# Expert outputs scattered to token order by POOL, with empty slots skipped, in an encoder layer with a mixture of experts

## The chip, the cores and the metric

The kernel runs on one core of a Trainium2 chip. The engines named here are TensorE (PE in the profile, with its weight loads as PEld), VectorE (DVE), ScalarE (ACT), GpSimd (POOL) and SyncE (SP, whose DMA queue appears as SPq). DMAs issued by SP and ScalarE go through the hardware queue q1, those issued by POOL through the software queue q0; all of them run on the same 16 DMA engines. The metric is device time in microseconds of one execution. "Span" is the time from the first to the last instruction that the hardware profiler saw in one profiled execution.

## What is computed

One layer of an encoder over 512 prompt tokens and 256 sample tokens, width 1024: a mixer (differential attention and dilated attention from one input projection) and then a hierarchical mixture of experts. The change touches only the second part:

```python
def hier_moe(h, w_group, w_router, w_exp_gate, w_exp_up, w_exp_down):
    t = h.reshape(B * S, D)
    gl = t @ w_group                       # 4 groups, the best one is taken
    gi = argmax(gl); gw = softmax(gl)[gi]
    esel = (t @ w_router)[gi]              # 4 experts in the group
    tv, ti = top_k(esel, 2)
    tw = softmax(tv) * gw                  # two weights per token
    for e in range(16):                    # SwiGLU experts, 1024 -> 256 -> 1024
        he = silu(t @ w_exp_gate[e]) * (t @ w_exp_up[e])
        out += dense_w[:, e] * (he @ w_exp_down[e])
# y = rmsnorm(x + hier_moe(rmsnorm(x)))
```

Each of the 768 tokens goes to two of 16 experts, so there are 1,536 routed rows. The data is 32-bit throughout; a product is made as three passes over a high and a low part of each operand (lines 881 to 883), so every weight matrix is first split into `e_hi` and `e_lo`.

## The kernel before

Everything lies on one core, in hand-written queues: each engine has its own list of instructions, ordered by semaphores. The expert part works on tiles of 128 slots. Slots are sorted by expert: every expert has at least one tile, and experts with over 128 rows get a further one, so the number of tiles is only known at run time (`loop_count`, a register). A slot without a row is an empty slot. Three tiles are written out, then a loop does two tiles a turn, then the last two are written out (`loops, 3` and `loops, 4`).

VectorE computes the slot of each routed row (`fl`, `slots_u`). TensorE multiplies two one-hot matrices to get `table_u`, the token number of each slot of each tile (0 for an empty slot); filler transposes (`spin`) fill its waits. For each tile `j` then:

- POOL, `gather(r, j)`: copies one column of `table_u` to `column`, waits for the copy, and issues an indirect DMA that gathers the 128 token rows from `h2_rows` in HBM into `xg`. It waits until TensorE has turned the tile two before.
- TensorE, `turn_rows`: transposes `xg`; `gate_up`: 48 matmuls of 512 columns; `down` of the tile before: 12; `turn_hidden`.
- ScalarE: the high parts (`e_hi`) of gate and up for the tile two ahead and of down for the next one.
- VectorE: the low parts `e_lo` of gate and up of the tile two ahead (a pair of subtractions on 2048 columns, line 1843; where the expert is the same as before, a pair of copies, line 1856), and the copy of the output of the tile before from PSUM to `y_sb` (`copy_y`, two buffers).
- POOL, `split_lo_part(r, j, 2)`: the low part of the down matrix, after ScalarE's high part (line 789, or 794 for a reused expert).
- SP: loads of the next weights into `e_raw`, and `store_y`, a plain 512 KB store of `y_sb` to `expert_rows` in slot order.

POOL's order in the loop is `gather(r, j + 2)`, `split_lo_part(r, j, 2)` for j = 3, 4. SP's is two loads, a store, a load.

The last tile is not stored: its outputs are added from SBUF by a one-hot product (`turn_last`, `sum_last`). After the loop SP loads the residual rows `x1` back, waits for the two last stores and releases POOL. POOL then issues twelve indirect gathers, two for each of the 6 token tiles, from `expert_rows` into `yg`; TensorE and VectorE add the two weighted outputs to `x1`, normalise and store. Rows of the last tile are redirected and their weights set to zero before (`s_redirect`).

Ahead of the loop SP fills 11 tiles of `expert_rows` (the slots beyond the first 16 tiles) with zeros.

Of the kernel before, what the change touches and what calls it, by code (L numbers as in the profile page):

```python
# [24 lines left out]
F32 = mybir.dt.float32  # L25
# [32 lines left out]
SET = 3  # L58
SEGMENTS = E + SET

SEC_DIFF, SEC_SAMPLE_DIFF, SEC_NEAR, SEC_SAMPLE_NEAR = 0, 1024, 1536, 2560
# [158 lines left out]
def build(nc, x_prompt, x_sample, rel_bias, norm_mix, w_in, lam_q1, lam_k1, lam_q2, lam_k2, subln_g,  # L220
# [6 lines left out]
    x1_dram = nc.dram_tensor("x1_rows", [T, D], F32)  # L227
    y_dram = nc.dram_tensor("expert_rows", [(E + OV_MAX) * P, D], F32)

    with ctx:  # L230
        def sem(name):
            return ctx.enter_context(nc.semaphore(name))
# [111 lines left out]
        table_u = at("table_u", [P, TILES_PAD], U32, A_S + 8576)  # L344
        column = at("column", [P, 2], U32, A_S + 8960)
        fl = at("fl", [P, 2, NT], F32, A_S + 8704)
# [4 lines left out]
        lg_parts = at("lg_parts", [P, 2, P], F32, A_S + 8992 + 4096)  # L351
        assert A_S + 8992 + 4096 + 1024 <= A_END

# [90 lines left out]
        s_table = sem("s_table")  # L444
        s_tab = sem("s_tab")
        s_regs = sem("s_regs")
        s_eraw = [[sem(f"s_eraw{c}_{i}") for i in range(2)] for c in range(3)]
# [19 lines left out]
        s_diag = sem("s_diag")  # L467
        s_redirect = sem("s_redirect")
        s_hotlast = sem("s_hotlast")
# [7 lines left out]
        s_fill = sem("s_fill")  # L477
        s_ystored = sem("s_ystored")
        s_gain3 = sem("s_gain3")
# [16 lines left out]
        wg_v = w_group[0].rearrange("(k p) g -> p k g", p=P)  # L496

        y_rows = y_dram.ap().rearrange("(n p) d -> n p d", p=P).rearrange("n p d -> p n d")

# [48 lines left out]
        def _(sp):  # L548
# [67 lines left out]

            def store_y(r, j):
                sp.wait_ge(s_y, r * 2 + (j + 1))
                sp.nop()
                sp.dma_start(y_rows[:, bass.ds(r * 2 + j, 1) if not isinstance(r, int) else slice(j, j + 1), :],  # L620
                             y_sb[:, j % 2:j % 2 + 1, :]).then_inc(s_yout[j % 2], 16)


            sp.wait_ge(s_main, MAIN_NO[("a", KD - 1)] + 1)
            for c in range(3):
# [3 lines left out]
            sp.wait_ge(s_gps, 2 + VEC_TILES + 1)  # L629
            sp.dma_start(y_dram.ap().rearrange("(n p) d -> p n d", p=P)[:, E:, :],  # L630
                         y_sb[:, 0, :].unsqueeze(1).broadcast_to([P, OV_MAX, D])).then_inc(s_fill, 16)

# [43 lines left out]

            store_y(loops, 0)
            load_tile(loops, 4, (2,))
            store_y(loops, 1)

# [22 lines left out]
        def _(gp):  # L703
# [72 lines left out]

# [20 lines left out]


            gp.wait_ge(s_tab, 1)
            for done in s_h2out:  # L800
# [18 lines left out]
            for t in range(NT):  # L819
                for k in (0, 1) if t in PRE_ADDED else (1, 0):  # L820
                    gp.indirect_dma_start(yg[:, t, k, :], None, y_dram.ap(),
                                          bass.IndirectOffsetOnAxis(ap=slots_u[:, 0, k, t:t + 1], axis=0)).then_inc(s_yg[t][k], 16)


        @block.tensor
        def _(pe):
# [344 lines left out]
            last.then_inc(s_table, 1)  # L1171
            spin(48)

# [42 lines left out]
            def down(r, j):  # L1216
# [3 lines left out]
                if late(r, j, 1):  # L1220
                    pe.wait_ge(s_y, r * 2 + j)
                hi, lo = e2(e_hi[par][2]), e2(e_lo[par][2])
                for cc in range(2):
# [83 lines left out]
        def _(act):  # L1307
# [302 lines left out]
            split_expert(loops, 4, (2,))  # L1610
            act.wait_ge(s_redirect, 1)
            for t in range(NT):
# [36 lines left out]
        def _(dve):  # L1649
# [338 lines left out]
            dve.wait_ge(s_table, 1)  # L1988
            dve.tensor_copy(table_u[:, :], main[1][:, 512:512 + TILES_PAD]).then_inc(s_tab, 1)

# [10 lines left out]
            dve.tensor_scalar(regs[:, 0, 0:1], regs[:, 0, 0:1], 2, None, ALU.subtract).then_inc(s_regs, 1)  # L2001

            def route_weights():
# [7 lines left out]
                rt(dve.tensor_tensor(wt[:, 1, :], wt[:, 0, :], value(5), ALU.mult))  # L2011

# [68 lines left out]
            rt(dve.tensor_scalar(within, relative, 0.0, None, ALU.is_ge))  # L2081
            rt_on(dve.tensor_tensor(weighed, within, wt[:, :, :], ALU.mult))
            rt(dve.scalar_tensor_tensor(fl[:, :, :], within, -float(P), fl[:, :, :], ALU.mult, ALU.add))
            rt_on(dve.tensor_tensor(wt[:, :, :], wt[:, :, :], weighed, ALU.subtract))
            rt_on(dve.tensor_tensor(late_f[:, 9, :], weighed[:, 0, :], weighed[:, 1, :], ALU.add))
            dve.tensor_copy(slots_u[:, 0, :, :], fl[:, :, :]).then_inc(s_redirect, 1)
            dve.wait_ge(s_rt, count[0])
# [113 lines left out]
```

## Time and profile before

| | |
|---|---|
| time, median of 3 runs | 894.85 us (892.72 to 894.9) |
| profiled execution: its time | 895.71 us |
| profiled execution: span | 893.9 us |
| TensorE busy | 862.2 us (96%) |
| VectorE busy | 459.8 us (51%) |
| ScalarE busy | 391.8 us (44%) |
| POOL busy | 189.0 us (21%) |
| DMA | 141.95 MB, mean 159 GB/s |
| granted TensorE clock, mean | 0.987 of full speed |

The shares are averages over the whole span. The expert tiles begin near 668 us and end near 864 us; POOL's 21% fall nearly all there. A row of a timeline gives the start and the duration of one instruction (or of several of one kind, as x2), and in square brackets how long its engine had been idle before and what ended that.

### The profile page before, as it was taken

To read this page: it belongs to the slowest core of one execution; us is meant where nothing else is said; L and a number is where in the kernel's file an instruction comes from. 1 tells how busy PE (TensorE), PEld (TensorE's weight loads), DVE (VectorE), ACT (ScalarE), POOL (GpSimd) and SP (SyncE) were. 2 spreads that over 40 slices of the span, in tenths; PEclk is the share of its full clock that TensorE was granted. 3 is DMA by queue.
4 is the path that set the end of the run, shared out by engine and by line. 5 is a ranking of instruction groups with operands and counts; after the bars stand their busy time and mean duration, and the time that the engine had idled before them with its cause. 6 is when DMAs were issued, how large, how long until landed. Compare 5 with 4: busy or idle time off the path is not lost.

```text
span 893.9 us, 13782 instructions
## 1 busy us (share of the span) xinstructions
PE 862.2 (96%) x5248; PEld 729.5 (82%) x5248; DVE 459.8 (51%) x762; ACT 391.8 (44%) x555; POOL 189.0 (21%) x140
## 2 busy tenths in 40 slices
PE   7999999999999999999999999999988999899995
PEld 7988888898788888888888878888777877688863
DVE  5511356455429642324231246613688877867737
ACT  5432444454432543333334112314535667767643
POOL 2010010000100001100100000400003778777651
PEclk8999999999999999999999999999989999999999
DMA  9333132222121313231220211793879999988777
GB/s 302 105 66 96 48 77 59 66 70 56 37 70 42 95 48 64 72 90 47 35 75 17 95 48 51 223 391 128 282 254 331 364 358 381 382 302 287 255 282 299
DMA packets 97459, 141.95 MB, mean 159 GB/s; under 512 B 4720, under 2 KB 75600, under 8 KB 97392
## 3 DMA queue, kind: packets, MB, share of 16 engines
q1 hardware_dynamic: 89200, 114.50, 37.9%
q0 software_dynamic: 8176, 26.46, 10.6%
q8 instruction: 37, 0.61, 0.3%
q10 hardware_dynamic: 32, 0.26, 0.3%
q14 instruction: 14, 0.11, 0.0%
HBM read 116.31 MB, written 24.90 MB: 158 GB/s over the span
## 4 chain that ended last, share of the span: by engine, by line
PE 79%; DVE 6%; DMA 5%; issue 3%; ACT 3%; SPq 2%; POOL 1%; POOLq 0%; ACTq 0%; DVEq 0%
PE main L881 21%; PE main L882 20%; PE main L883 20%; PE work L967 3%; PE work L937 2%; DMA xg<-h_rows,column 2%; PE main L1001 2%; PE work L984 2%; PE work L1187 1%; PE work L954 1%; DMA e_raw<-in_w_exp_down 1%; DMA x_in<-in_x_prompt 1%; SPq L620 1%; PE work L883 1%; PE work L881 1%
## 5 line engine op out<-in xcount | busy, mean ns | idle before, releaser
L881 PE MATMUL main<-ht_hi,w_hi 128*128 128x512 f32 (+1 forms) x576 | 198.3, 344 | 0.0
L882 PE MATMUL main<-ht_lo,w_hi 128*128 128x512 f32 (+1 forms) x576 | 194.1, 337 | 0.0
L883 PE MATMUL main<-ht_hi,w_lo 128*128 128x512 f32 (+1 forms) x576 | 193.9, 337 | 0.0
L1660 DVE TENSOR_TENSOR w_lo<-raw,w_hi 128x2048 fp32r<-128x2048 f32 x29 | 66.4, 2289 | 232.5 <-ACT w_hi L1317 232.5
L881 PEld LDWEIGHTS main<-ht_hi,w_hi 128*128 128x128 f32 x576 | 109.3, 190 | 18.1 <-issue 6.6
L883 PEld LDWEIGHTS main<-ht_hi,w_lo 128*128 128x128 f32 x576 | 109.2, 190 | 11.7
L882 PEld LDWEIGHTS main<-ht_lo,w_hi 128*128 128x128 f32 x576 | 109.4, 190 | 10.7
L729 POOL DMA_DIRECT2D bias<-bias_vectors x16 | 12.3, 766 | 401.8 <-DVE nmx L1726 175.4
L881 PE MATMUL main<-w_hi,ht_hi 128*128 128x256 f32 (+1 forms) x304 | 95.9, 315 | 0.0
L883 PE MATMUL main<-w_hi,ht_lo 128*128 128x256 f32 (+1 forms) x304 | 93.1, 306 | 0.0
L882 PE MATMUL main<-w_lo,ht_hi 128*128 128x256 f32 (+1 forms) x304 | 93.1, 306 | 0.0
L1843 DVE TENSOR_TENSOR e_lo<-e_raw,e_hi 128x2048 fp32r<-128x2048 f32 x32 | 73.4, 2329 | 18.7 <-ACT e_hi L1482 18.7
L1482 ACT ACTIVATE e_hi<-e_raw 128x2048 fp32r<-128x2048 f32 x38 | 71.4, 1910 | 18.9 <-DMA e_raw<-in_w_exp_down 7.9
L1317 ACT ACTIVATE w_hi<-raw 128x2048 fp32r<-128x2048 f32 x29 | 55.4, 1910 | 24.7 <-PE main L883 24.2
L881 PEld LDWEIGHTS main<-w_hi,ht_hi 128*128 128x128 f32 x304 | 58.3, 192 | 6.9 <-issue 3.9
L881 PE MATMUL main<-e_hi,xt_hi 128*128 128x512 f32 x152 | 61.9, 407 | 0.0
L883 PEld LDWEIGHTS main<-w_hi,ht_lo 128*128 128x128 f32 x304 | 58.2, 192 | 2.6
L882 PEld LDWEIGHTS main<-w_lo,ht_hi 128*128 128x128 f32 x304 | 58.3, 192 | 2.1
L882 PE MATMUL main<-e_lo,xt_hi 128*128 128x512 f32 x152 | 59.9, 394 | 0.0
L883 PE MATMUL main<-e_hi,xt_lo 128*128 128x512 f32 x152 | 59.8, 393 | 0.0
L1370 ACT ACTIVATE prob<-prob,nmx 128x512 f32<-128x512 f32 (+1 forms) x48 | 30.7, 641 | 40.6 <-DVE nmx L1719 40.6
L1407 ACT ACTIVATE blk<-main 128x768 f32<-128x768 f32 x16 | 13.0, 811 | 79.3 <-PE main L883 79.3
(319 smaller groups left out, 1575.5 us busy)
## 6 DMA issues: line engine op xcount, KB each, us to landing
e_raw<-in_w_exp_gate SPq DMA_DIRECT2D x16, 1024.0 KB, 8.8
e_raw<-in_w_exp_up SPq DMA_DIRECT2D x16, 1024.0 KB, 10.6
e_raw<-in_w_exp_down SPq DMA_DIRECT2D x16, 1024.0 KB, 8.3
raw<-in_w_in SPq DMA_DIRECT2D x30, 512.0 KB, 5.1
expert_rows<-y_sb SPq DMA_DIRECT2D x18, 512.0 KB, 8.3
raw<-in_w_in SPq DMA_DIRECT2D x8, 1024.0 KB, 5.4
expert_rows<-y_sb SPq DMA_DIRECT2D x1, 5632.0 KB, 22.8
raw<-in_w_out SPq DMA_DIRECT2D x4, 1024.0 KB, 6.3
```

The costliest lines, as they stand in the source:

```text
L881: pe.matmul(out, s_hi, m_hi, start=(first and i == 0), stop=False)
L882: pe.matmul(out, s_hi, m_lo, start=False, stop=False)
L883: last = pe.matmul(out, s_lo, m_hi, start=False, stop=(final and i == n - 1))
L937: last = pe.matmul(ps[:, at0:at0 + S], query_columns(blk[rows, DIFF_Q[h], :], t), blk[rows, DIFF_K[h], s0:s0 + S], start=True, stop=True)
L967: last = pe.transpose(ps[:, P * i:P * i + P], prob[:, u % 2, c:c + P], ident[:, :])
L984: last = pe.matmul(ps[:, 0:P], v, prob_t[:, u % 2, P * i:P * i + P], start=(i == 0), stop=(i == n - 1))
L1001: last = pe.matmul(ps[HD * x:HD * x + HD, :], v, prob_t[:, x, P * i:P * i + P], start=(i == 0), stop=(i == n - 1))
L1317: act.activation(w_hi[:, c % 2, :], raw[:, c % 2, :], ACT.Copy).then_inc(s_whi, 1)
L1370: last = act.activation(pr, pr, ACT.Exp, bias=nmx[:, i, c:c + 1], accum_out=den[:, i, c:c + 1])
L1482: act.activation(e_hi[par][c], e_raw[par][:, c, :], ACT.Copy).then_inc(s_ehi[c], 1)
L1660: dve.tensor_tensor(w_lo[:, c % 2, :], raw[:, c % 2, :], w_hi[:, c % 2, :], ALU.subtract).then_inc(s_wlo, 1)
L1843: dve.tensor_tensor(e_lo[par][c], e_raw[par][:, c, :], e_hi[par][c], ALU.subtract).then_inc(s_elo[c], 1)
```

## The change

The output rows of an expert tile are written to HBM in token order instead of slot order. A second table, `row_u`, gives for each slot the row `768 * k + token` (k is 0 for the best expert of the token, 1 for the second). POOL scatters `y_sb` by it, tile by tile, in its own loop, in place of SP's stores. Empty slots now hold an index above the bounds (1024 in `table_u`, 2048 and more in `row_u`) and are skipped by the bounds check, in the scatters and in the gathers of `h2_rows`. At the end SP loads `yg` by twelve plain DMAs, since the rows lie in order; the loads of `x1` for token tiles 4 and 5 are issued among these. The fill covers 12 tiles instead of 11. The redirect of the last tile's rows and weights goes away.

```diff
+NO_TOKEN = 1024
-    y_dram = nc.dram_tensor("expert_rows", [(E + OV_MAX) * P, D], F32)
+    y_dram = nc.dram_tensor("expert_rows", [2 * T, D], F32)
...
             def tile(r, j):
                 load_tile(r, j + 4, (0, 1))
-                store_y(r, j - 1)
                 load_tile(r, j + 3, (2,))
...
-            store_y(loops, 2)
-            load_x1(2)
-            store_y(loops, 3)
-            sp.wait_ge(s_yout[0], loops * 16 + 16 * 2)
-            sp.sem_inc(s_ystored, 1)
-            sp.wait_ge(s_yout[1], loops * 16 + 16 * 2)
-            sp.sem_inc(s_ystored, 1)
+            for done in s_yout:
+                sp.wait_ge(done, loops * 16 + 16 * 2)
+            sp.nop()
+            for t in range(NT):
+                if t == 3:
+                    load_x1(2)
+                for k in (0, 1) if t in PRE_ADDED else (1, 0):
+                    row = T * k + P * t
+                    sp.dma_start(yg[:, t, k, :], y_dram.ap()[row:row + P, :]).then_inc(s_yg[t][k], 16)
...
                 gp.indirect_dma_start(xg[:, j % 2, :], None, h2_dram.ap(),
-                                      bass.IndirectOffsetOnAxis(ap=ids, axis=0)).then_inc(s_xg[j % 2], 16)
+                                      bass.IndirectOffsetOnAxis(ap=ids, axis=0), bounds_check=T - 1,
+                                      oob_is_err=False).then_inc(s_xg[j % 2], 16)
...
+            def scatter_y(r, j):
+                if isinstance(r, int):
+                    ids = row_u[:, j:j + 1]
+                else:
+                    ids = column_y[:, j % 2:j % 2 + 1]
+                    if late(r, j, 3):
+                        gp.wait_ge(s_yout[j % 2], r * 16 + 16 * (j // 2))
+                    gp.tensor_copy(ids, row_u[:, bass.ds(r * 2 + j, 1)]).then_inc(s_column_y, 1)
+                    gp.wait_ge(s_column_y, r * 2 + j)
+                gp.wait_ge(s_y, r * 2 + (j + 1))
+                gp.sem_inc(s_scatters, 1)
+                gp.indirect_dma_start(y_dram.ap(), bass.IndirectOffsetOnAxis(ap=ids, axis=0), y_sb[:, j % 2, :], None,
+                                      bounds_check=2 * T - 1, oob_is_err=False).then_inc(s_yout[j % 2], 16)
...
             split_lo_part(0, 2, 2)
+            gp.wait_ge(s_rowtab, 1)
+            scatter_y(0, 0)
             with gp.Fori(0, loops) as r:
                 for j in (3, 4):
                     gather(r, j + 2)
                     split_lo_part(r, j, 2)
+                    scatter_y(r, j - 2)
             split_lo_part(loops, 3, 2)
+            scatter_y(loops, 1)
             split_lo_part(loops, 4, 2)
-            gp.wait_ge(s_redirect, 1)
-            gp.wait_ge(s_ystored, 2)
-            for t in range(NT):
-                for k in (0, 1) if t in PRE_ADDED else (1, 0):
-                    gp.indirect_dma_start(yg[:, t, k, :], None, y_dram.ap(), ...)
+            scatter_y(loops, 2)
+            scatter_y(loops, 3)
...
-            spin(48)
+            spin(8)
+            for i in range(2 * NT):
+                k, t = divmod(i, NT)
+                pe.wait_ge(s_hot_row, k + 1)
+                last = pe.matmul(main[1][:, 512 + TILES_PAD:512 + 2 * TILES_PAD], hot_slot[:, k, t, :], hot_tile[:, k, t, :],
+                                 start=(i == 0), stop=(i == 2 * NT - 1))
+            last.then_inc(s_rowtable, 1)
+            spin(26)
...
+            for k in range(2):
+                dve.tensor_scalar(hot_tile[:, k, :, :], hot_tile[:, k, :, :], 0.0, float(T * k - NO_TOKEN),
+                                  ALU.is_lt, ALU.mult).then_inc(s_hot_row, 1)
...
+            dve.wait_ge(s_rowtable, 1)
+            dve.tensor_copy(ids[:, :], main[1][:, 512:512 + TILES_PAD]).then_inc(s_rt, 1)
+            dve.scalar_tensor_tensor(row_u[:, :], main[1][:, 512 + TILES_PAD:512 + 2 * TILES_PAD], 2.0 * NO_TOKEN, ids[:, :],
+                                     ALU.add, ALU.add).then_inc(s_rowtab, 1)
```

## Rows read from the trace of the kernel before

**Rows 1.** Windows of three stretches: busy us by engine, clock, DMA share, GB/s.
```profile
700.00:782.00 82.00, 76.22 (x360) 62.33 (x359) 65.93 (x57) 58.13 (x50) 61.65 (x23) 0.97 1.05 375
782.00:850.00 68.00, 68.00 (x330) 57.06 (x329) 49.47 (x53) 46.84 (x42) 48.91 (x19) 0.98 0.82 283
600.00:620.00 20.00, 20.00 (x100) 16.49 (x98) 5.39 (x6) 10.36 (x19) 0.00 (x0) 1.00 0.38 156
```

**Rows 2.** Waits of TensorE from 660 on: total us, times, longest.
```profile
PE work L1187 <- DMA xg<-h_rows,column: 5.4, 3, 3.0
```

**Rows 3.** Timeline of POOL: start, us, operation, [idle before, releaser].
```profile
713.24 4.64 POOL L789 TENSOR_TENSOR e_lo0d<-e_raw,e_hi0d 128x2048 fp32r<-128x2048 f32 x1
717.80 2.28 POOL L771 COPY column<-table_u 128x1 uint32 x1
720.87 2.22 POOL L774 DMA_INDIRECT xg<-h_rows,column  x1 [0.79 <-POOL column L771]
723.11 4.62 POOL L789 TENSOR_TENSOR e_lo<-e_raw,e_hi 128x2048 fp32r<-128x2048 f32 x1
727.66 0.19 POOL L771 COPY column<-table_u 128x1 uint32 x1
728.63 0.96 POOL L774 DMA_INDIRECT xg<-h_rows,column  x1 [0.79 <-POOL column L771]
```

**Rows 4.** Timeline of VectorE, one operation before the loop and one in it.
```profile
674.94 3.03 DVE L2008 TENSOR_SCALAR r<-r 128x6 f32<-128x6 f32 x1
...
717.61 4.63 DVE L1843 TENSOR_TENSOR e_lo<-e_raw,e_hi 128x2048 fp32r<-128x2048 f32 x2 [1.46 <-ACT e_hi L1482]
```

**Rows 5.** Line 774: ns min/median/max, first to last start; landing in us.
```profile
L774 POOL DMA_INDIRECT xg<-h_rows,column x14: 965/2236/2818, 698.5 to 831.3; - x14
L774 POOL DMA_INDIRECT xg<-h_rows,table_u x5: 938/969/1441, 662.7 to 681.7; - x5
...
DMA to landing us min/median/max: 4.7/8.1/9.6
```

**Rows 6.** Waits of POOL, 702 to 850: total us, times, longest.
```profile
POOL e_lo0d L789 <- ACT e_hi0d L1482: 11.7, 6, 5.0
...
POOL e_lo L789 <- ACT e_hi L1482: 9.7, 4, 4.3
POOL e_lo L794 <- ACT e_hi L1495: 6.2, 3, 4.5
```

**Rows 7.** Timeline of POOL beside VectorE's copies of reused weights.
```profile
810.68 1.18 POOL L771 COPY column<-table_u 128x1 uint32 x1
```

**Rows 8.** Timeline around the end: POOL, SP's queue, POOL, TensorE twice.
```profile
851.36 5.29 POOL L789 TENSOR_TENSOR e_lo0d<-e_raw,e_hi0d 128x2048 fp32r<-128x2048 f32 x1 [3.40 <-ACT e_hi0d L1482]
...
854.79 0.34 SPq L620 DMA_DIRECT2D expert_rows<-y_sb  x1
...
861.08 0.97 POOL L821 DMA_INDIRECT yg<-expert_rows,slots_u  x1 [4.43 <-SPq L695]
...
865.53 1.96 PE L1283 MATMUL work<-yg,diag 128*128 128x512 f32 x4 [0.55 <-DMA yg<-expert_rows,slots_u]
...
876.42 1.88 PE L1283 MATMUL main<-yg,diag 128*128 128x512 f32 x4
```

**Rows 9.** Line 821, the output gathers: ns min/median/max.
```profile
L821 POOL DMA_INDIRECT yg<-expert_rows,slots_u x12: 933/937/1730, 861.1 to 875.6; - x12
```

**Rows 10.** Timeline of TensorE ahead of the first tile.
```profile
658.60 2.99 PE L1169 MATMUL main<-hot_tile,hot_slot 128*128 128x32 f32 x12 [2.48 <-DVE hot_tile L1984]
661.43 7.24 PE L1156 MATMUL work<-ident 128*128 128x128 f32 x48
```

**Rows 11.** DMA issues of the page: the fill, KB, us to landing.
```profile
expert_rows<-y_sb SPq DMA_DIRECT2D x1, 5632.0 KB, 22.8
```

**Rows 12.** DMA issues: final stores, KB each, us to landing.
```profile
y_prompt<-x SPq DMA_DIRECT2D x4, 512.0 KB, 3.1
```

**Rows 13.** Line 771, POOL's copies of indices: ns min/median/max.
```profile
L771 POOL COPY column<-table_u x14: 177/202/2294, 697.5 to 829.3; 128x1 uint32 x14
```

More of the change, by code:

```diff
@@ L345, in build @@
         column = at("column", [P, 2], U32, A_S + 8960)
+        column_y = at("column_y", [P, 2], U32, A_S + 7840)
         fl = at("fl", [P, 2, NT], F32, A_S + 8704)
@@ L351, in build @@
         lg_parts = at("lg_parts", [P, 2, P], F32, A_S + 8992 + 4096)
+        row_u = at("row_u", [P, TILES_PAD], U32, A_S + 8992 + 4096)
         assert A_S + 8992 + 4096 + 1024 <= A_END
@@ L445, in build @@
         s_tab = sem("s_tab")
+        s_hot_row = sem("s_hot_row")
+        s_rowtable = sem("s_rowtable")
+        s_rowtab = sem("s_rowtab")
+        s_column_y = sem("s_column_y")
+        s_weights = sem("s_weights")
+        s_scatters = sem("s_scatters")
         s_regs = sem("s_regs")
@@ L467, in build @@
         s_diag = sem("s_diag")
-        s_redirect = sem("s_redirect")
         s_hotlast = sem("s_hotlast")
@@ L477, in build @@
         s_fill = sem("s_fill")
-        s_ystored = sem("s_ystored")
         s_gain3 = sem("s_gain3")
@@ L615, in load_tile @@
                         sp.sem_inc(s_eraw[c][j % 2], 16)
[L617 to L621, printed above, removed]
             sp.wait_ge(s_main, MAIN_NO[("a", KD - 1)] + 1)
@@ L629, in _ @@
             sp.wait_ge(s_gps, 2 + VEC_TILES + 1)
-            sp.dma_start(y_dram.ap().rearrange("(n p) d -> p n d", p=P)[:, E:, :],
-                         y_sb[:, 0, :].unsqueeze(1).broadcast_to([P, OV_MAX, D])).then_inc(s_fill, 16)
+            sp.dma_start(y_dram.ap().rearrange("(n p) d -> p n d", p=P),
+                         y_sb[:, 0, :].unsqueeze(1).broadcast_to([P, 2 * NT, D])).then_inc(s_fill, 16)
             load_expert(2, 0, 2, 0)
@@ L1221, in down @@
                     pe.wait_ge(s_y, r * 2 + j)
+                else:
+                    pe.wait_ge(s_rowtab, 1)
                 hi, lo = e2(e_hi[par][2]), e2(e_lo[par][2])
@@ L1610, in _ @@
             split_expert(loops, 4, (2,))
-            act.wait_ge(s_redirect, 1)
+            act.wait_ge(s_weights, 1)
             for t in range(NT):
@@ L1988, in _ @@
             dve.wait_ge(s_table, 1)
-            dve.tensor_copy(table_u[:, :], main[1][:, 512:512 + TILES_PAD]).then_inc(s_tab, 1)
+            dve.tensor_scalar(table_u[:, :], main[1][:, 512:512 + TILES_PAD], float(NO_TOKEN), None,
+                              ALU.add).then_inc(s_tab, 1)
+            for k in range(2):
+                dve.tensor_scalar(hot_tile[:, k, :, :], hot_tile[:, k, :, :], 0.0, float(T * k - NO_TOKEN),
+                                  ALU.is_lt, ALU.mult).then_inc(s_hot_row, 1)
             rt(dve.tensor_tensor(ended[:, :, :], over(ends, [P, TILES_PAD, SEGMENTS], 1),
@@ L2001, in _ @@
             dve.tensor_scalar(regs[:, 0, 0:1], regs[:, 0, 0:1], 2, None, ALU.subtract).then_inc(s_regs, 1)
+            dve.wait_ge(s_rowtable, 1)
+            dve.tensor_copy(ids[:, :], main[1][:, 512:512 + TILES_PAD]).then_inc(s_rt, 1)
+            count[0] += 1
+            dve.wait_ge(s_rt, count[0])
+            dve.scalar_tensor_tensor(row_u[:, :], main[1][:, 512 + TILES_PAD:512 + 2 * TILES_PAD], 2.0 * NO_TOKEN, ids[:, :],
+                                     ALU.add, ALU.add).then_inc(s_rowtab, 1)
             def route_weights():
@@ L2010, in route_weights @@
                 rt(dve.tensor_tensor(wt[:, 0, :], value(11), value(9), ALU.mult))
-                rt(dve.tensor_tensor(wt[:, 1, :], wt[:, 0, :], value(5), ALU.mult))
+                dve.tensor_tensor(wt[:, 1, :], wt[:, 0, :], value(5), ALU.mult).then_inc(s_weights, 1)
             def rows_lo(r, j):
@@ L2081, in _ @@
             rt(dve.tensor_scalar(within, relative, 0.0, None, ALU.is_ge))
-            rt_on(dve.tensor_tensor(weighed, within, wt[:, :, :], ALU.mult))
-            rt(dve.scalar_tensor_tensor(fl[:, :, :], within, -float(P), fl[:, :, :], ALU.mult, ALU.add))
-            rt_on(dve.tensor_tensor(wt[:, :, :], wt[:, :, :], weighed, ALU.subtract))
+            dve.wait_ge(s_weights, 1)
+            rt(dve.tensor_tensor(weighed, within, wt[:, :, :], ALU.mult))
             rt_on(dve.tensor_tensor(late_f[:, 9, :], weighed[:, 0, :], weighed[:, 1, :], ALU.add))
-            dve.tensor_copy(slots_u[:, 0, :, :], fl[:, :, :]).then_inc(s_redirect, 1)
             dve.wait_ge(s_rt, count[0])
@@ L2181 @@
     small[:, C_EXTRA:C_EXTRA + SET] = -P * np.arange(1, SET + 1)
-    small[:, C_TOKEN:C_TOKEN + NT] = P * np.arange(NT)[None, :] + i[:, None]
+    small[:, C_TOKEN:C_TOKEN + NT] = P * np.arange(NT)[None, :] + i[:, None] - NO_TOKEN
     small[:, C_FOLD:C_FOLD + N_LOGITS] = i[:, None] % 32 == np.arange(N_LOGITS)[None, :]
```

5 lines of the change are left out of this document (removed).

## The prediction, made before the changed kernel ran

> **What bounds the kernel now.** I read the stretches by engine first, then the issue orders of POOL and VectorE inside the expert loop, then the waits, then the end of the timeline. In [rows 1] TensorE is busy for 76.22 of the 82 us from 700 to 782, with the DMA engines full (share 1.05), and without a gap from 782 to 850 (DMA share 0.82). So the loop over 19 expert tiles is first limited by something beside TensorE and then by TensorE. What TensorE waits for in the first part is the gather of a tile's token rows: three waits, 5.4 us [rows 2]. That gather is issued by POOL, so the reader should look at POOL's own cycle.
>
> [rows 3] shows one such cycle with nothing in it but POOL's work: the subtraction that splits a down matrix (4.64 us from 713.24), the copy of a column of indices (2.28), a wait of 0.79 for that copy to complete, the gather's issue (2.22), and the next split at 723.11: 9.87 us. One cycle later the copy takes 0.19 and the issue 0.96. What lengthens them stands in [rows 4]: VectorE's two subtractions for a gate and an up matrix (4.63 us from 717.61, each 2.3) run just then, and POOL's copy, which starts at 717.80, ends with the first, and the issue, which starts at 720.87, ends 0.85 us behind the second. The exclusion works both ways: VectorE's operation on 6 columns at 674.94 took 3.03 us, as long as a split of POOL was running. So VectorE's pair and POOL's split don't overlap, and POOL's small instructions wait for the running half of a pair.
>
> **The change, part by part.** The reference point is the profiled execution: span 893.9 us, its time 895.71, against a median of 894.85 over the three runs shown.
>
> *Scatter in POOL's loop.* Each tile gets a second index copy, its 0.79 us wait and a second indirect issue. Unheld that is 0.19 + 0.79 + 0.96 = 1.94 us [rows 3]. The new wait on the scatter two tiles back holds nothing: that one was issued two POOL cycles, over 19 us, earlier, and indirect transfers land within 9.6 us of their issue [rows 5]. The wait for the copied output is over too, as the output is two tiles old. Queued behind the scatter on POOL are the next gather, for which TensorE waits, and the next split. Cover: POOL's waits for ScalarE ahead of its splits sum to 11.7 + 9.7 + 6.2 = 27.6 us between 702 and 850 [rows 6]; 14 scatters of 1.94 are 27.2. So even perfectly packed they use up all there is, and the waits are uneven (the longest of each kind is 5.0, 4.3 and 4.5, the other ten average 1.4). Packing isn't perfect: once POOL's cycle exceeds TensorE's, VectorE's pair is ready when the split ends, as in [rows 3, 4], because the gather that TensorE waits for comes later and VectorE is then held by the split. In that phase the first copy and first issue after the split (now the scatter's) are held, and the second set (the gather's) comes after the pair and is unheld. The cycle is then 9.87 + 1.94 = 11.81 us. For the three tiles that reuse an expert's weights, VectorE's pair is two shorter copies, and POOL's copy was held to 1.18 [rows 7]; with an issue about as long as that the cycle is 4.64 + 1.18 + 0.79 + 1.18 + 1.94 = 9.73.
>
> The sum along POOL: the split at 713.24 comes 1.94 later, at 715.2. Seven full cycles (VectorE preparing tiles 6 to 12) lead to 797.9; then 9.73, 11.81, 9.73, 11.81, 9.73 to the split of tile 16 at 850.7. Behind it there is no gather, so its cycle is 9.93; one split with a scatter (4.64 + 1.94) follows, and the last tile's split starts at 867.2, before at 851.36 [rows 8]: 16 us later. The last tile's rows, gathered just ahead of 850.7, let it start no sooner.
>
> No row shows a scatter or a gather with a bounds check. From below an issue costs nothing extra over 0.96; from above it is the longest issue at the end of the kernel, 1.73 [rows 9], which over two issues in 13 cycles would add 20 us. I take 0.96, the nearest row: the scatter too handles 128 rows of 4 KB by one column of indices.
>
> *The rule on who issues.* The Trainium skill (SBUF — State Buffer, sections "SBUF: two separate sides" and "A bandwidth-pool intuition that's wrong") says that the descriptors of a DMA issued by POOL wait while VectorE holds the shared ports, and that a DMA meant to run beside VectorE belongs on the queue of SP or ScalarE; it speaks against moving the store to POOL. The trace agrees that the issue is held. By that page the issue would end 115 ns behind the VectorE operation, where the row shows 0.85 us; by its figure the cycle would be 0.74 us shorter, an estimate of 9.6 us less over 13 cycles and a time near 906.
>
> *Empty slots skipped.* There are 19 tiles of 128 slots (14 and 5 gathers) [rows 5] for 2 x 768 routed rows: 1,536 of 2,432, so 37% of slots are empty. At 0.52 MB a tile each for gather and store, 0.39 MB of 4.19 (with 3.15 of weights) goes away. At 375 GB/s [rows 1] a full tile needs 11.2 us of DMA before and 10.2 after. Where DMA was the limit, eight tiles would win up to 8 us; behind a POOL cycle of 11.8 they win nothing. If a skipped slot still moved its row, 11.2 would also lie under 11.8: the sum stays.
>
> *SP's queue* loses 18 stores, and the weight loads queued behind them start earlier. What TensorE waits for is the gather, so this is priced at nothing; if POOL were not the limit it would be part of the gain in the rival below.
>
> *Ahead of the loop.* TensorE's 48 filler transposes (7.24 us, 0.15 each) become 34 and 12 small matmuls (2.99 for 12) [rows 10]: 5.1 + 3.0 = 8.1, at most 0.9 us more; below nothing, as the first gather lands in that time. VectorE gets two 192-column operations and two small ones ahead of its first split. I take 0.5. The fill of the output rows grows from 5632 to 6144 KB, 2.1 us by its 22.8 us [rows 11]; it is followed by a stretch from 600 to 620 with a DMA share of 0.38 [rows 1], which covers it; without that cover it would cost those 2.1.
>
> *The end.* Before, the last store is issued at 854.79, the first output gather at 861.08, and TensorE starts with a gathered tile at 865.53; POOL's issues then pace the loads, and from 876.42 TensorE and VectorE work through without a wait for loads [rows 8]. After, POOL has the last split (851.36 + 5.29 = 856.65) and then two scatters, 2 x 1.94, to 860.5. Landing takes between 3.5 us (first output gather: issued to 862.05, used at 865.53) and 5.5 (last store's chain, 854.79 to about 860.3, as SP's wait released POOL for 861.08): 864.0 to 866.0. The first plain load lands 3.1 later (a 512 KB transfer in the quiet end [rows 12]), at 867 to 869, and the others at 1.4 us each by 375 GB/s [rows 1]; the x1 rows of token tiles 4 and 5, loaded earlier before, now lie among them. The tenth is what TensorE needs for its work of 876.42: 9 x 1.4 later, 879.6 to 881.6. So the end costs 3.2 to 5.2 us more, or nothing if the loads come at the highest rates and the scatters land at once; I take 3.5. VectorE's last copy also waits for the scatter of the tile before, issued ahead of POOL's last split and landed some 5 us later; TensorE's last tile runs meanwhile, so nothing, and 2 us if that cover is short. The redirect that goes leaves three small operations off VectorE: nothing.
>
> Sum: 16 + 0.5 + 3.5 = +20 on 895.7: 915.7, or 914.9 by the median; I give 915.
>
> **The rivals.** *Half packed:* the scatters use POOL's waits where there are any, and VectorE's pair often falls elsewhere. Ten cycles then grow by 0.5 to 1.1 us each (1.94 less about 1.4, up to some holding), +5 to +11 and 3.5 at the end, less a few for the transfers: 903. For it: half of the copies are unheld now (median 0.20 [rows 13]). Against it: each delay pushes the phase towards that of [rows 3].
>
> *Faster, by the holds going away:* if POOL's small instructions fell outside VectorE's pairs, its cycle would be 4.64 + 2 x 1.94 = 8.5 us. The gathers now run from 698.5 to 831.3, 13 intervals of 10.2 [rows 5]; without TensorE's gaps from 700 to 782 (5.8 us) and the 3% of lowered clock there (2.3 us) [rows 1] they would be about 9.6, an estimate of TensorE's own pace. Then the skipped bytes and the freed SP queue count: the 8.1 us go, 3.5 come at the end, giving 890 to 891. It decides at 9.6 - 8.5 = 1.1 us of holding a tile. Against it: already with one set of small instructions a tile the median issue is 2.24 us [rows 5], 1.28 of it holding.
>
> *A wash:* the transfers saved pay for what POOL adds: within 0.3% of 895.
>
> **How the numbers follow.** 0.3%, 2.7 us, is what a measurement here can tell from no change. POOL-bound as summed: 0.62 (907 to 930, the top by three quarters of the dearer issue). Half packed: 0.20. Wash: 0.07. Faster: 0.11. The range leaves out the last and a little of the top: 897 to 930. Slower is 0.62 + 0.20 = 0.82.
>
> **What will show it.** Right: POOL's splits 11 to 12 us apart while VectorE prepares new experts, almost no wait for ScalarE ahead of them, copies and issues near 2.2 us behind each split, VectorE's pairs starting at a split's end; gaps in TensorE of 2 us a tile ended by the gather; DMA share under 1 in the loop. At the end, the first output load some 3 to 5 us later against the last split. Fewer packets on the software queue if skipped slots move nothing. Wrong: splits under 10 us apart and a gapless TensorE; or issues much over 1 us when no VectorE pair runs.

## The result, and the profile after the change

The changed kernel takes 923.84 us (median of 6 runs, 917.41 to 925.31); the kernel before, beside it on the same chip, 894.49 (6 runs, 892.72 to 898.42). The ratio is 1.031, 95% interval 1.0272 to 1.0349: slower, by 28 us as the ratio has it and 29 as the medians lie. Five more runs of the unedited change later gave 922.3 and 1.0317 (1.0291 to 1.0342). Foreseen were 915 us, between 897 and 930. The profiled execution has a span of 922.7 us (893.9 before), a time of 924.49 and a mean granted clock of 0.977.

The windows of three stretches (busy us of TensorE, its weight loads, VectorE, ScalarE and POOL, then TensorE's granted clock, DMA share, GB/s) answer to [rows 1]:

```profile
700.00:782.00 82.00, 69.95 (x315) 56.76 (x313) 59.23 (x50) 49.38 (x43) 68.91 (x34) 0.94 0.93 315
782.00:850.00 68.00, 58.24 (x276) 47.93 (x276) 51.13 (x43) 44.64 (x39) 54.75 (x30) 0.97 0.66 224
```

In both, TensorE now has gaps (12.1 and 9.8 us; 5.8 and none before) and the DMA engines are less loaded. POOL is busy for 68.9 of 82 us, and that is without the waits between its copies and its issues. What TensorE waits for is what it waited for in [rows 2], four times as long (its waits from 690 to 880: total us, times, longest):

```profile
PE work L1209 <- DMA xg<-h_rows,column: 22.6, 8, 4.6
```

The timeline of POOL shows why the gather is late (start, us, operation, [idle before, releaser]); it answers to [rows 3]:

```profile
741.37 4.61 POOL L790 TENSOR_TENSOR e_lo0d<-e_raw,e_hi0d 128x2048 fp32r<-128x2048 f32 x1
745.91 2.26 POOL L808 COPY column_y<-row_u 128x1 uint32 x1
749.13 2.10 POOL L812 DMA_INDIRECT expert_rows<-y_sb,column_y  x1 [0.96 <-POOL column_y L808]
751.23 0.20 POOL L771 COPY column<-table_u 128x1 uint32 x1
752.28 1.03 POOL L774 DMA_INDIRECT xg<-h_rows,column  x1 [0.85 <-POOL column L771]
753.33 4.63 POOL L790 TENSOR_TENSOR e_lo<-e_raw,e_hi 128x2048 fp32r<-128x2048 f32 x1
757.87 0.21 POOL L808 COPY column_y<-row_u 128x1 uint32 x1
759.04 1.03 POOL L812 DMA_INDIRECT expert_rows<-y_sb,column_y  x1 [0.96 <-POOL column_y L808]
760.08 1.97 POOL L771 COPY column<-table_u 128x1 uint32 x1
762.90 2.23 POOL L774 DMA_INDIRECT xg<-h_rows,column  x1 [0.85 <-POOL column L771]
765.14 4.64 POOL L790 TENSOR_TENSOR e_lo0d<-e_raw,e_hi0d 128x2048 fp32r<-128x2048 f32 x1
```

From split to split there is nothing but POOL's own work and the waits for its own copies: 4.61 + 2.26 + 0.96 + 2.10 + 0.20 + 0.85 + 1.03 = 12.0 us, and no wait for ScalarE is left (before, [rows 6]). In each of the two cycles shown, one copy and one issue of the four small instructions are held, that is, they take some 2 us where they take 0.20 and 1.03 by themselves. VectorE's timeline says by what ([rows 4] before):

```profile
744.28 6.06 DVE L1867 TENSOR_TENSOR e_lo<-e_raw,e_hi 128x2048 fp32r<-128x2048 f32 x2 [1.47 <-ACT e_hi L1506]
...
759.72 4.49 DVE L1867 TENSOR_TENSOR e_lo<-e_raw,e_hi 128x2048 fp32r<-128x2048 f32 x2 [1.38 <-ACT e_hi L1506]
```

The first pair, ready at 744.28 while POOL still splits, needs 6.06 us instead of 4.49; it ends at 750.34, and POOL's held issue at 751.23. The second ends at 764.21, POOL's held issue at 765.13. Which of POOL's instructions is held depends on when the pair starts; the sum is the same in both cycles (11.96 and 11.81 us from split to split).

For TensorE some of the gaps cost more than their length. After a wait of 2.82 us for a gather that ended at 711.33, the windows (columns as above) show its clock at half, 1.2 instead of 2.4 GHz, and a few microseconds later at full again:

```profile
712.90:715.80 2.90, 2.90 (x8) 2.28 (x7) 2.90 (x4) 0.58 (x1) 2.03 (x3) 0.50 1.02 368
718.00:722.00 4.00, 4.00 (x19) 3.29 (x18) 0.84 (x2) 1.98 (x2) 3.90 (x2) 1.00 0.88 322
```

Of the seven waits of 1.7 us and more between 700 and 855, four are followed by such a stretch (the waits of 2.82, 3.05, 4.61 and 4.42 us) and three are not (2.39, 3.02 and 1.75). As long as POOL's cycle sets the pace, this isn't the limit; behind the last gather and at the end it counts.

At the end, the timelines of POOL, of SP's queue and of TensorE answer to [rows 8]:

```profile
866.76 5.04 POOL L795 TENSOR_TENSOR e_lo<-e_lo0d,ones 128x2048 fp32r<-128x2048 f32 x1 [4.69 <-ACT e_hi L1519]
...
875.21 5.11 POOL L790 TENSOR_TENSOR e_lo0d<-e_raw,e_hi0d 128x2048 fp32r<-128x2048 f32 x1 [1.30 <-ACT e_hi0d L1506]
...
881.73 1.00 POOL L812 DMA_INDIRECT expert_rows<-y_sb,column_y  x1 [1.28 <-issue]
...
883.87 0.98 POOL L812 DMA_INDIRECT expert_rows<-y_sb,column_y  x1 [0.95 <-POOL column_y L808]
...
887.11 3.46 SPq L695 DMA_DIRECT2D yg<-expert_rows  x6
890.62 1.39 SPq L683 DMA_DIRECT2D x<-x_rows  x2
892.05 3.26 SPq L695 DMA_DIRECT2D yg<-expert_rows  x6
...
890.79 1.95 PE L1307 MATMUL work<-yg,diag 128*128 128x512 f32 x4 [1.98 <-DMA yg<-expert_rows]
...
903.61 3.68 PE L1307 MATMUL main<-yg,diag 128*128 128x512 f32 x4 [2.22 <-DMA yg<-expert_rows]
```

The last split starts 23.85 us later than before (875.21 against 851.36), and from there to the end it is 47.5 us (42.5 before): 23.85 + 4.95 is the whole of the 28.8 us of span. Both scatters of the end stand behind that split, though the first has been ready since 873, and the two x1 loads push six output loads back. The last row shows one thing more: these four matmuls take 3.68 us, where those of the kernel before take 1.88 [rows 8]. The granted clock from 903.6 to 907.3 is 0.54 of full speed, behind a wait of 2.22 us.

### The profile page after: what moved, and what is told of

The parts are those of the page before. It is cut to its first block, busy times and chain, and to the rows that moved or that the text cites. A ratio compares the mean times of both kernels' runs of the same rounds, so it can differ in the third digit from the quotient of the medians.

```text
span 922.7 us, 13837 instructions
## 1 busy us (share of the span) xinstructions
PE 870.7 (94%) x5246; PEld 734.3 (80%) x5246; DVE 470.8 (51%) x763; ACT 391.5 (42%) x555; POOL 208.3 (23%) x163
## 4 chain that ended last, share of the span: by engine, by line
PE 70%; issue 10%; DVE 6%; DMA 5%; POOL 4%; ACT 3%; POOLq 1%; SPq 1%; ACTq 0%; DVEq 0%
PE main L896 18%; PE main L897 17%; PE main L898 17%; PE work L982 3%; DMA xg<-h_rows,column 3%; PE work L952 2%; PE main L1016 2%; PE work L999 2%; POOL column_y L808 2%; POOL expert_rows L812 1%; PE work L969 1%; DMA yg<-expert_rows 1%; POOLq L546 1%; DMA x_in<-in_x_prompt 1%; PE work L896 1%
## 5 line engine op out<-in xcount | busy, mean ns | idle before, releaser
L729 POOL DMA_DIRECT2D bias<-bias_vectors x16 | 12.2, 763 | 400.9 <-DVE nmx L1750 175.4
L1867 DVE TENSOR_TENSOR e_lo<-e_raw,e_hi 128x2048 fp32r<-128x2048 f32 x32 | 77.0, 2445 | 19.4 <-ACT e_hi L1506 19.4
L1506 ACT ACTIVATE e_hi<-e_raw 128x2048 fp32r<-128x2048 f32 x38 | 71.1, 1907 | 13.6 <-issue 5.2
L896 PE MATMUL main<-e_hi,xt_hi 128*128 128x512 f32 x152 | 63.8, 419 | 0.0
L898 PE MATMUL main<-e_hi,xt_lo 128*128 128x512 f32 x152 | 61.7, 406 | 0.0
```

Of the source, the lines that this page charges most:

```text
L896: pe.matmul(out, s_hi, m_hi, start=(first and i == 0), stop=False)
L898: last = pe.matmul(out, s_lo, m_hi, start=False, stop=(final and i == n - 1))
L1506: act.activation(e_hi[par][c], e_raw[par][:, c, :], ACT.Copy).then_inc(s_ehi[c], 1)
L1867: dve.tensor_tensor(e_lo[par][c], e_raw[par][:, c, :], e_hi[par][c], ALU.subtract).then_inc(s_elo[c], 1)
```

## The experiments

Each is compared with the kernel before, run beside it (893.0 to 894.6 us).

**POOL's index copies made by ScalarE.** The scatter and the gather stay where they are; ScalarE writes both columns a tile ahead.

```diff
  # POOL, gather and scatter_y
- gp.tensor_copy(ids, table_u[:, bass.ds(r * 2 + j, 1)]).then_inc(s_column, 1)
- gp.wait_ge(s_yout[j % 2], r * 16 + 16 * (j // 2))
- gp.tensor_copy(ids, row_u[:, bass.ds(r * 2 + j, 1)]).then_inc(s_column_y, 1)
  # ScalarE, behind rows_hi(r, j + 1) of each tile
+ next_ids(r, j + 3)
+ next_rows(r, j - 2)
  ...
+ def next_ids(r, j):
+     n = slice(j, j + 1) if isinstance(r, int) else bass.ds(r * 2 + j, 1)
+     act.activation(column[:, j % 2:j % 2 + 1], table_u[:, n], ACT.Copy).then_inc(s_column, 1)
+ def next_rows(r, j):
+     act.wait_ge(s_y, r * 2 + (j + 1))
+     act.activation(column_y[:, j % 2:j % 2 + 1], row_u[:, bass.ds(r * 2 + j, 1)], ACT.Copy).then_inc(s_column_y, 1)
  ...
```

> The changed kernel with both index copies taken from Pool: ScalarE writes column and column_y in the tile ahead, so that behind each split Pool only issues the scatter and the gather. Theory (Pool's time per tile sets the pace): a cycle loses 0.20 + 0.85 of the unheld copy and 2.26 + 0.96 of the held one, and may lengthen the second issue by 1.1, so 12.05 falls to 8 to 9 us, under TensorE's own 10 or so; the loops then cost what they cost before, and what is left of the loss is the end's 5 us and the prologue's 0.6: 897 to 905 us. Rival (lateness of a chain: scatter or gather data arrive late whatever Pool does, or DMA traffic): 918 us or more. Rival (VectorE's pair holds Pool up to the pair's end, however few instructions Pool has): the cycle stays at 4.64 + 4.4 + 1.0 + 1.0 = 11, 908 to 914 us.

Measured: 894.18 us, ratio 1.0002 (0.9981 to 1.0023). The 28 us are gone. POOL's timeline of this kernel, and below it POOL's waits from 702 to 850 and TensorE's from 690 to 880:

```profile
744.15 4.98 POOL L789 TENSOR_TENSOR e_lo<-e_raw,e_hi 128x2048 fp32r<-128x2048 f32 x1 [3.25 <-ACT e_hi L1502]
749.29 1.02 POOL L808 DMA_INDIRECT expert_rows<-y_sb,column_y  x1 [0.16 <-issue]
750.61 2.10 POOL L773 DMA_INDIRECT xg<-h_rows,column  x1 [0.31 <-issue]
753.52 4.99 POOL L789 TENSOR_TENSOR e_lo0d<-e_raw,e_hi0d 128x2048 fp32r<-128x2048 f32 x1 [0.81 <-ACT e_hi0d L1502]
```

```profile
POOL e_lo0d L789 <- ACT e_hi0d L1502: 9.9, 7, 3.7
POOL e_lo L789 <- ACT e_hi L1502: 7.4, 4, 3.3
POOL e_lo L794 <- ACT e_hi L1515: 5.0, 3, 3.4
```

```profile
PE work L1205 <- DMA xg<-h_rows,column: 3.1, 3, 1.3
```

POOL needs 4.98 + 0.16 + 1.02 + 0.31 + 2.10 = 8.6 us of its 9.37 here, one issue still held, and has 22.3 us of waits for ScalarE again. So neither the scatter itself, nor its landing, nor the traffic made the loss, but the length of POOL's cycle. The time is 3 us below what I expected: the end shrank too, from 47.5 to 43.4 us behind the start of the last split (848.03). Of these 4.1 us, 2.0 come from the last scatters (853.39 and 854.69, 5.4 and 6.7 us behind that start, before 6.5 and 8.7), which have no copies between them. Another 1.7 come from TensorE's clock: behind the same wait for output rows (2.21 us) the four matmuls and what follows them up to the next product take 2.74 us here, with the clock at full, and 4.45 in the changed kernel.

**VectorE's pair cut to one column**, in the changed kernel and in the one before:

```diff
- dve.tensor_tensor(e_lo[par][c], e_raw[par][:, c, :], e_hi[par][c], ALU.subtract).then_inc(s_elo[c], 1)
+ cols = slice(0, 1) if late(r, j, SET + 1) else slice(0, 2048)
+ dve.tensor_tensor(e_lo[par][c][:, cols], e_raw[par][:, c, cols], e_hi[par][c][:, cols],
+                   ALU.subtract).then_inc(s_elo[c], 1)
  ...   # the copies for a reused expert: one column too
```

> The changed kernel with VectorE's two gate and up remainders of each loop tile (e_lo, chunks 0 and 1) cut to one column; that part of the remainders is left out, so the products use stale values, and its time counts alone. Theory (Pool is held by VectorE's pair, and that makes the cycle 12): behind each split nothing is held, the cycle is 4.64 + 0.20 + 0.96 + 1.04 + 0.20 + 0.85 + 1.03 = 8.9 us, TensorE's pace sets the end again, and the time is 30 to 20 us below the changed kernel's 924, 894 to 904. Rival (the issues are slow by themselves, or the DMA queues limit): within 8 us of 924.

> The kernel before with the same cut of VectorE's pair to one column (the same part left out). Theory: Pool had slack there, so little changes, 886 to 895 us, and the difference to the changed kernel with the same cut shrinks from 29 us to 5 to 9 (the end and the prologue). Rival: it falls by as much as the changed kernel does, and the difference stays near 29.

Measured: 896.21 us for the changed kernel (1.0021, 1.0004 to 1.0038) and 888.66 for the one before (0.9931, 0.9907 to 0.9956). The difference shrinks from 28 or 29 to 7.6 us. POOL's timeline of the changed kernel with the cut:

```profile
737.56 0.18 POOL L808 COPY column_y<-row_u 128x1 uint32 x1
738.69 1.02 POOL L812 DMA_INDIRECT expert_rows<-y_sb,column_y  x1 [0.96 <-POOL column_y L808]
739.71 0.20 POOL L771 COPY column<-table_u 128x1 uint32 x1
740.76 1.03 POOL L774 DMA_INDIRECT xg<-h_rows,column  x1 [0.85 <-POOL column L771]
743.03 4.61 POOL L790 TENSOR_TENSOR e_lo<-e_raw,e_hi 128x2048 fp32r<-128x2048 f32 x1 [1.25 <-ACT e_hi L1506]
```

All of POOL's instructions are there, none is held, and POOL waits for ScalarE before the split. The holding by VectorE's pair is what turns 8.8 us of work into 12. The one before gains 0.7 per cent (5.9 us) from the same cut; its gathers are held as well [rows 3], though how much of the gain is theirs wasn't measured. So of the 26 us that the cut gives back here, up to 5.9 may be VectorE's freed time; the experiment above leaves VectorE's pair whole and is free of that doubt.

**The gather ahead of the scatter** behind each split, the gather then being that of one tile further (the one past the last tile finds only empty slots):

```diff
+ gather(0, 5)
  ...
  for j in (3, 4):
-     gather(r, j + 2)
      split_lo_part(r, j, 2)
+     gather(r, j + 3)
      scatter_y(r, j - 2)
  ...
```

> The changed kernel with the gather issued ahead of the scatter behind each split, so that rows are asked for some 3 to 4 us earlier in the cycle and the gather of one tile further is issued in its place. Theory (Pool's throughput sets the pace): the same instructions per tile, 919 to 927 us. Rival (what costs is only that the gather comes late in the cycle, so its landing of 4 to 5 us is in the open): 914 us or less.

Measured: 919.88 us (1.0274, 1.024 to 1.0308), 2.4 us under the unedited change. The splits still come 12.1 us apart (752.42, 764.49, 776.61). TensorE's waits for the gather fall from 22.6 to 13.4 us in all, but 5.8 us of waits for VectorE's `he_lo` come instead, and the time stays within 2.4 us, less than the unedited change's runs differ among themselves (919.19 to 924.8). The place of the gather in the cycle isn't the cause, its length is.

**One copy for both columns**, the two tables side by side, in the order scatter, gather:

```diff
- gp.tensor_copy(ids, table_u[:, bass.ds(r * 2 + j, 1)]).then_inc(s_column, 1)
- gp.tensor_copy(ids, row_u[:, bass.ds(r * 2 + j, 1)]).then_inc(s_column_y, 1)
+ gp.tensor_copy(pair_u[:, j % 2, :].unsqueeze(2), tabs[:, :, bass.ds(r * 2 + j, 1)]).then_inc(s_column, 1)
  ...   # the gather is that of one tile further, as above
```

> The changed kernel in the order scatter, gather behind each split, with one Pool copy for both columns (the two index tables lie side by side, so a single two-element copy fetches the row of this scatter and the tokens of the next gather) in place of two copies. Theory (each microsecond taken from Pool's cycle shows up in the time, tile by tile): the cycle of a tile loses 0.20 + 0.85 less 0.3 between the two issues, 12.05 to 11.3, over 16 or 17 tiles 12 us; the two-element copy may take a little longer; 908 to 916 us. Rival (only the held copy right behind the split matters, the rest is covered): 920 us or more. Rival (the pair of VectorE holds one instruction less): 905 us or less.

Measured: 908.66 us (1.0167, 1.0143 to 1.019), 13.6 under the unedited change and 11.2 under the experiment before. POOL's timeline of this kernel:

```profile
757.38 4.61 POOL L790 TENSOR_TENSOR e_lo0d<-e_raw,e_hi0d 128x2048 fp32r<-128x2048 f32 x1
761.94 2.25 POOL L805 COPY pair_u<-tabs 128x2 uint32 x1
765.13 2.10 POOL L816 DMA_INDIRECT expert_rows<-y_sb,pair_u  x1 [0.94 <-POOL pair_u L805]
767.53 1.06 POOL L774 DMA_INDIRECT xg<-h_rows,pair_u  x1 [0.31 <-issue]
768.62 4.62 POOL L790 TENSOR_TENSOR e_lo<-e_raw,e_hi 128x2048 fp32r<-128x2048 f32 x1
```

A full cycle is 11.24 us, as expected. But not every cycle is full: from 704.14 to 789.94 eight of them take 85.8 us, 10.7 each, against 97.3 in the changed kernel (704.64 to 801.97), 12.2 each. With fewer small instructions the pair holds less in some cycles (from 726.17 to 736.33 a cycle takes 10.16 us), and POOL waits for ScalarE again in a few. So that 13.6 us lie near the forecast 12 is partly luck: the loss per cycle was taken as 0.75 us and was 1.4 in these eight. What is shown is the direction, that a shorter cycle of POOL gives a shorter time.

**Skipping alone**: the kernel before, with the marker in the table and the bounds on the h2 gathers.

```diff
+ bounds_check=T - 1, oob_is_err=False     # on the gathers of h2_rows
- dve.tensor_copy(table_u[:, :], main[1][:, 512:512 + TILES_PAD]).then_inc(s_tab, 1)
+ dve.tensor_scalar(table_u[:, :], main[1][:, 512:512 + TILES_PAD], float(NO_TOKEN), None, ALU.add).then_inc(s_tab, 1)
  ...   # the token numbers in the host's table less NO_TOKEN
```

> The kernel before with one part of the change alone: empty slots are skipped in the gathers of h2 rows (marker in the table, bounds on the gathers); results are stored in slot order and gathered at the end as before. Theory (the loss comes from the scatter's instructions on Pool and from the end): TensorE sets the pace and Pool has slack, so 890 to 896 us against 894.5. Rival (bounds and skipped slots make an indirect transfer itself dearer on Pool or later in landing): 897 us or more. Rival (fewer bytes in the shared queues help): 889 us or less.

Measured: 893.07 us (0.9991, 0.9976 to 1.0006): no difference. In this kernel, where POOL isn't the limit, the bounds cost nothing that shows in the time (an unheld issue takes 1.03 us, before 0.96), and the 3.7 MB that aren't moved bring nothing.

**The end alone**: in the changed kernel, VectorE takes the last tile's down remainder, and the last x1 rows are loaded ahead of the wait.

```diff
- split_lo_part(loops, 4, 2)      # POOL, ahead of the last two scatters
+ split_expert(loops, 4, (2,))    # VectorE, behind the last copy to y_sb
  load_x1(1)
+ load_x1(2)                      # SP, no longer among the output loads
  for done in s_yout:
```

> The changed kernel with two edits of its end: the last tile's down remainder is taken by VectorE instead of Pool, so that Pool's last scatters are not queued behind it, and the last two x1 row tiles are loaded where they were loaded before, ahead of the wait for the scatters and not among the result loads. Theory: the end behind the last split is 5.0 us longer than before because the scatters queue behind that split (6.5 us from its start to the first scatter, 8.7 to the second) and two x1 loads stand among the result loads (about 1.4 us); this gives back 3 to 6 us, 918 to 921. Rival (the end is set by the bandwidth of the twelve result loads whatever their order): 922 us or more.

Measured: 917.63 us (1.0268, 1.0246 to 1.029), 4.7 under the unedited change's 922.3 (6.2 under its first 923.84). That is about the 5 us by which the end had grown, and a little more than the expected 918 to 921. The two edits weren't told apart.

**Both repairs**, and then with VectorE's remainder moved ahead of its last copies to y_sb:

> Both repairs together: ScalarE writes the index columns, VectorE takes the last tile's down remainder, and the last x1 rows are loaded early. Theory: the 894.2 of the first repair, less what the end's waits for result rows cost there (0.5 + 0.9 + 2.2 in the trace), 890 to 892.5 us, some 0.3 to 0.5 per cent below the kernel before. Rival (the end is bound by the bandwidth of the result loads): 893.5 us or more, no difference to the kernel before.

> Both repairs together as before, with VectorE's last down remainder one place earlier: ahead of the copies of the last stored y, in the 3.1 us for which VectorE waits there for a scatter's landing, and not between those copies and the last hidden product. Theory (in the first try the remainder's 2.28 us stood in front of the hidden product, which came 1.2 us later than with the first repair alone; TensorE paused and its clock in the end fell to 0.92): this gives 1.2 to 3 us back, 889.5 to 891.5. Rival (the end is bound elsewhere, by VectorE's chain of six output tiles from the first sum on): 892 us or more, as in the first try.

> The first try of both repairs once more, beside the second try on the same chip. Theory: 892 to 893.5 us, 1 to 3 us above the second try. Rival: no difference between the two tries.

Measured: the first try 892.63 us (0.9984, 0.9969 to 1.0; just above the expected 892.5) and in the second round of runs 891.68 (0.9983, 0.997 to 0.9996); the second try 890.53 (0.9965, 0.9954 to 0.9977). So there is a version that beats the kernel before, by 3 us, and the changed one by over 30. The intervals of the two tries overlap, so the 1.2 us between them are likely, not sure. The timeline of VectorE in the second try:

```profile
849.07 2.29 DVE L1877 TENSOR_TENSOR e_lo0d<-e_raw,e_hi0d 128x2048 fp32r<-128x2048 f32 x1 [0.63 <-issue]
852.47 0.69 DVE L2139 COPY y_sb<-main 128x512 f32<-128x512 f32 x1 [1.11 <-DMA expert_rows<-y_sb,column_y]
853.08 0.68 DVE L2141 COPY y_sb<-main 128x512 f32<-128x512 f32 x1
854.45 0.42 DVE L2081 SCALAR_TENSOR_TENSOR he<-tanh_g,main 128x256 f32<-128x256 f32 x1 [0.69 <-ACT tanh_g L1599]
```

The remainder now fills two thirds of the wait for the scatter. But the first reason that I gave for a gain isn't seen: the last hidden product starts at 854.45, in the first try beside it at 854.27. The gain comes behind it (34.6 us to the end against 35.7), and the second reason that I gave, TensorE's clock, is there. The row of the first try, and below it that of the second:

```profile
855.47 3.29 PE L1293 MATMUL main<-x,ident 128*128 128x512 f32 x4
855.65 1.88 PE L1293 MATMUL main<-x,ident 128*128 128x512 f32 x4
```

From there to the next such product the granted clock is 0.72 of full speed in the first try and 1.00 in the second. VectorE's first output sum starts at 866.27 and 864.84, its second at 868.89 and 867.89, and from the second on VectorE works nearly without a wait to the end in both, so 1.0 us of the difference stays. Why the clock fell in the one and not in the other isn't shown; ahead of these matmuls TensorE had paused for 0.89 and 0.46 us.

**The change unedited, once more**, as a base:

> The changed kernel once more, unedited, in five rounds: the six runs so far reach from 917.4 to 925.3, too wide a base for edits that move a few microseconds. Nothing is told apart by theory; expected 918 to 925 us, and with it the gain of the edit of the end alone (917.6) and of the exchanged order (919.9) is known to about 2 us.

Measured: 922.3 us (919.19 to 924.8), ratio 1.0317.

## Why the prediction was right, and where its sum was short

The mechanism is the one that was forecast, and the likeliest case came: POOL-bound, slower, inside the range. The point was 8.8 us low. By the steps:

- *POOL's cycle becomes the limit.* Right. With the holding removed (896.2) or POOL's copies removed (894.2) nearly all of the loss goes; with a shorter cycle it shrinks (908.7); with the same cycle in another order it stays (919.9).
- *The last split 16 us later.* This is the term that was mis-sized: it was 23.85, 8 us more. About 2.0 came at the start: the split of tile 4 was expected at 715.2 and started at 717.16, as the tile ahead of it was already held like the later ones (its split started at 704.64, before at 702.97, and its own cycle took 12.5 us). 2.1 came from the seven cycles up to 801.97, which took 84.8 us, not 82.7. Of these, 1.45 are two pauses of POOL ahead of a split, in which it waits for nothing that the profile shows and for which the sum has no term; what they are stays open (the rows stand below this list). The other 0.7 are the unheld issue (1.03 instead of 0.96) and the waits for the copies (0.96 and 0.85 instead of 0.79), less a held issue that was shorter (2.10 instead of 2.22). The five around the reused experts took 53.4, not 52.8. The last two took 11.41 and 8.45, not 9.93 and 6.58: POOL waited 4.69 and 1.30 us for ScalarE there, where I had let POOL run through. Behind the last gather it is no longer POOL that sets the pace: ScalarE waited 5.89 us there for TensorE's gate product (up to 860.09, TensorE having waited 4.42 us for the gather and run at half its clock from 851.2), and the high part for which POOL's split waited comes behind that on ScalarE. 2.0 + 2.1 + 0.6 + 1.5 + 1.9 is 8.1, or 8.0 unrounded.
- *Ahead of the loop, 0.5.* TensorE's first transposes of gathered rows started at 669.15, before at 668.51: 0.6 (within the 23.85).
- *The end, 3.5 of 3.2 to 5.2.* It was 4.95, inside the bounds, but not by the forecast parts alone. The step to which the sum was taken, TensorE's work of 876.42, came 3.3 us later against the last split (28.4 us behind it, before 25.1), by the parts that the prediction names: scatters queued behind the last split, and x1 loads among the output loads. The other 1.6 have no term in the sum; they come behind that step, where the matmuls at half the clock take 1.8 us more. It isn't there in every execution: in the profiled execution of the five later runs the same matmuls stand behind the same wait (2.22 us), take 1.98 us at full clock, and the end is 46.4 us, 3.8 more than before. The first output load, forecast 3 to 5 us later, was issued 2.2 later (11.9 us behind the last split, before 9.7), and TensorE began with it 1.4 later. The removal of both parts gave 4.7 back.
- *The bounds check, taken as free.* Nearly: an unheld issue takes 1.02 to 1.06 us in the loop (0.96 before), two a tile. The upper bound of 1.73 was far off.
- *Empty slots, priced at nothing.* Right (though the sign named for it failed: the software queue shows more packets, not fewer, and it is the bytes that fell), also where POOL isn't the limit: skipping alone leaves the time where it was, and the first repair, with all of the change's savings in bytes, only equals the kernel before. The rival of a faster kernel (890 to 891) supposed that the holds go away and that the saved traffic then counts. With the holds nearly gone the time is 894.2: TensorE has 3.1 us of waits for gathers left, against 5.4 [rows 2], and little else to gain.
- *The half-packed rival (903)* came nowhere near: POOL's waits for ScalarE between 702 and 850 fell from 27.6 us [rows 6] to 0.8.

The two pauses of POOL, in brackets:

```profile
729.41 4.59 POOL L790 TENSOR_TENSOR e_lo<-e_raw,e_hi 128x2048 fp32r<-128x2048 f32 x1 [0.63 <-issue]
...
801.97 4.53 POOL L790 TENSOR_TENSOR e_lo<-e_raw,e_hi 128x2048 fp32r<-128x2048 f32 x1 [0.82 <-issue]
```

A held issue ends about 0.9 us behind VectorE's pair (0.89 and 0.92 in the timelines above, 0.85 in [rows 3, 4]). The Trainium skill (SBUF — State Buffer, section "A bandwidth-pool intuition that's wrong") gives 115 ns for this, from a VectorE copy; these rows, with VectorE's two-input subtractions and an indirect issue, don't agree, and the 906 us of the estimate by its figure lie some 18 below the 923.84 that were measured. The same page (section "SBUF: two separate sides") says that ScalarE waits for nobody at that port. Here its copies of index columns took 0.20 us also during a split of POOL (831.09 in the first try of both repairs, while a split ran from 830.46), so the first repair takes them out of POOL's cycle without their being held elsewhere.

## What to carry to other kernels

Before moving work to an engine that looks half idle, write down its cycle instruction by instruction and compare it with the pace of the engine that sets the time; a share of busy time hides both its waits between small instructions and the time for which another engine holds it. An indirect DMA costs its engine the issue, but also the copy of its indices and the wait for that copy, and here these cost as much as the issue (0.20 + 0.85 or 0.96 us against 1.03); a third engine that isn't held can do them a tile ahead. Queue the last transfers that the end depends on ahead of the last long instruction, not behind it.

## What the runs showed of the hardware

A slot that the bounds check skips still leaves a packet. In the kernel with skipping alone (the last two rows) the software queue shows as many packets as in the kernel before (the first two), 8,176, but 22.80 MB instead of 26.46:

```profile
DMA packets 97459, 141.95 MB, mean 159 GB/s; under 512 B 4720, under 2 KB 75600, under 8 KB 97392
...
q0 software_dynamic: 8176, 26.46, 10.6%
```

```profile
DMA packets 97459, 138.28 MB, mean 155 GB/s; under 512 B 5616, under 2 KB 76496, under 8 KB 97392
...
q0 software_dynamic: 8176, 22.80, 9.5%
```

The packets under 512 B rise from 4,720 to 5,616, by 896, which is the number of empty slots (19 x 128 - 1,536), and 896 rows of 4 KB are the 3.7 MB. In the changed kernel 18 scatters take the place of the 12 indirect gathers of the end; the software queue has 864 packets more, 144 for each of the six transfers more, and small packets rise again by 885:

```profile
DMA packets 97588, 135.19 MB, mean 147 GB/s; under 512 B 6501, under 2 KB 77381, under 8 KB 97520
...
q0 software_dynamic: 9040, 22.32, 9.0%
```

VectorE's pair and POOL's instructions exclude each other in both directions: a pair that was ready while POOL split took 6.06 us instead of 4.49, and POOL's small copy behind that split, 0.20 us by itself, 2.26. And a pause of TensorE of 2.82 us was followed by some 3 us at half the clock, so a gap behind a late gather can cost more than itself. It doesn't always: the same wait of 2.22 us at the end was followed by half the clock in one profiled execution of the changed kernel and by full clock in another.
